# Recurrent layer in one block: scan units interleaved with the remaining projections, output tile by tile

## The diff under test

The two parts become one block of engine programs. TensorE projects the x blocks 0 to 4 first; after unit 0, 2, 4, 6 and 8 it projects x blocks 5 to 9, after unit 1, 3, 5, 7 and 9 gate blocks 0 to 4, and after units 10 to 14 gate blocks 5 to 9. ScalarE copies each projected block after the activations of the same unit, and gate blocks are copied raw, with their gelu applied five at a time ahead of groups three and four. VectorE convolves blocks 0 to 7 before the first scan, and blocks 8 and 9 after the scans of units 1 and 3. The projections share two PSUM banks instead of four (x) and two (gate), and the ring of weights has four places instead of six and three. Both input and output weights are laid out by the host so that each transfer is contiguous per partition. The output weights are loaded after the last projection, in `hT` and in the space of the weight ring. Four output tiles get the contributions of blocks 0 to 4 before the last group is done, and then each of blocks 5 to 9 as it is ready; tiles go by token tile first, the half of the columns second.

```diff
+    NBG = 5
+    RING = 4
     with ExitStack() as ctx:
-        m = Pool(nc, ctx, "rgi")
-        normbc = m.sb("normbc", [P, 5 * D])
-        hN = m.sb("hN", [P, 2, D])
-        W = m.sb("W", [P, RING, DC, P])
-        raw = m.sb("raw", [P, 2, RAWW])
+        m = Pool(nc, ctx, "rg")
+        XC = m.sb("XC", [P, RB, XCW])
+        G = m.sb("G", [P, RB, SEQ])
+        wg = m.sb("wg", [P, 4, RB, P])
+        hT = m.sb("hT", [P, DC, TOK])
+        A = m.sb("A", [P, NBG, XCW])
+        big = m.sb("big", [P, 2 * NBG * XCW])
+        Mm, IX = (
+            big[:, s * NBG * XCW : (s + 1) * NBG * XCW].rearrange("p (i t) -> p i t", i=NBG) for s in range(2)
+        )
+        normbc = big[:, 0 : 5 * D]
+        hN = big[:, 5 * D : 7 * D].rearrange("p (b d) -> p b d", b=2)
+        late = m.sb("late", [P, RING * D + 2 * RAWW])
+        W = late[:, 0 : RING * D].rearrange("p (r k n) -> p r k n", r=RING, k=DC)
+        raw = late[:, RING * D :].rearrange("p (b t) -> p b t", b=2)
+        flat = hT[:].rearrange("p c t -> p (c t)")
+        W_half = [x[:, 0 : RB * 512].rearrange("p (k n) -> p k n", k=RB) for x in (flat, late)]
+        g1 = flat[:, RB * 512 : RB * 512 + D]
+        scan_ctx = m.sb("scan_ctx", [P, 2, CTX])
+        back = m.sb("back", [P, 2, SEQ])
+        HF = m.sb("HF", [P, NBG, SEQ])
+        cl, cl2 = m.sb("cl", [P, 2, RB]), m.sb("cl2", [P, 2, RB])
+        ba, bx = m.sb("ba", [P, 2, RB]), m.sb("bx", [P, 2, RB])
         cw, cb = m.sb("cw", [P, RB, CONV]), m.sb("cb", [P, RB])
         lam = m.sb("lam", [P, 2, RB])
         e1, z, z2, poly = (m.sb(x, [P, 2, RB]) for x in ("e1", "z", "z2", "poly"))
-        TR = m.ps("TR", [P, 2, D])
-        MM = m.ps("MM", [P, 4, 512])
+        ps, psG = m.ps("ps", [P, 3, 2, 512]), m.ps("psG", [P, 2, 512])
+        TR = ps[:, 0:2, :, :].rearrange("p a b c -> p a (b c)")
+        out_banks = [ps[:, 0, 0, :], ps[:, 1, 0, :], ps[:, 2, 0, :], psG[:, 0, :]]
...
+        units = [(g * NBG + i, d) for g in range(RB // NBG) for d in range(2) for i in range(NBG)]
+        first = [("x", b) for b in range(NBG)]
+        follows = {}
+        for i in range(NBG):
+            follows[2 * i] = ("x", NBG + i)
+            follows[2 * i + 1] = ("g", i)
+            follows[2 * NBG + i] = ("g", NBG + i)
+        blocks = first + [follows[u] for u in range(3 * NBG)]
+        turn_of = {kb: n for n, kb in enumerate(blocks)}
+        jobs = [
+            (kind, b, part) for kind, b in blocks for part in ((0, 1) if kind == "x" else (1,))
+        ]
+        job_of = {j: n for n, j in enumerate(jobs)}
+        span = ((0, CTX), (CTX, TOK))
...
+                for n, (kind, b) in enumerate(blocks):
+                    if n >= RING:
+                        sp.wait_ge(block_done, n - RING + 1)
+                    src = io["rg_w_inT"][b + (RB if kind == "x" else 0)].rearrange("p (k n) -> p k n", k=DC)
+                    sp.dma_start(W[:, n % RING, :, :], src).then_inc(w_in[n % RING], 16)
+                    if n == RING - 1:
+                        sp.dma_start(wg[:], io["rg_gatesT"]).then_inc(wg_in, 16)
+                sp.wait_ge(block_done, len(blocks))
+                sp.dma_start(W_half[0], io["rg_w_outT"][0].rearrange("p (k n) -> p k n", k=RB)).then_inc(wout_in, 16)
+                sp.dma_start(g1, mod_dram[1, 1, 2].partition_broadcast(P)).then_inc(wout_in, 16)
+                sp.wait_ge(conv_done, RB)
+                sp.dma_start(W_half[1], io["rg_w_outT"][1].rearrange("p (k n) -> p k n", k=RB)).then_inc(wout_in, 16)
+            @block.tensor
+            def _(pe):
+                def project(kind, b):
+                    n = turn_of[kind, b]
+                    pe.wait_ge(w_in[n % RING], 16 * (n // RING + 1))
+                    for part in (0, 1) if kind == "x" else (1,):
+                        a0, a1 = span[part]
+                        job = job_of[kind, b, part]
+                        if job >= 2:
+                            pe.wait_ge(mm_free, job - 1)
+                        for k in range(DC):
+                            ins = nc.tensor.matmul(
+                                psG[:, job % 2, 0 : a1 - a0], W[:, n % RING, k, :], hT[:, k, a0:a1],
+                                start=(k == 0), stop=(k == DC - 1),
+                            )
+                        ins.then_inc(mm_ready, 1)
+                    pe.wait_ge(mm_ready, job + 1)
+                    pe.sem_inc(block_done, 1)
+                norm.tensor(nc, pe)
+                pe.wait_ge(norm.hT_ready, 2 * NT)
+                for kind, b in first:
+                    project(kind, b)
+                pe.wait_ge(wg_in, 16)
+                for u, (b, d) in enumerate(units):
+                    pe.wait_ge(conv_done, b + 1)
+                    for k in range(2):
+                        job = 2 * u + k
+                        if job >= 3:
+                            pe.wait_ge(ri_taken, job - 2)
+                        for h in range(2):
+                            ins = nc.tensor.matmul(
+                                ps[:, job % 3, h, 0:HALF], wg[:, 2 * k + d, b, :], XC[:, b, h * HALF : (h + 1) * HALF],
+                                start=True, stop=True,
+                            )
+                        ins.then_inc(ri_ready, 1)
+                    if u in follows:
+                        project(*follows[u])
+                pe.wait_ge(ri_taken, 2 * len(units))
+                pe.wait_ge(mm_free, len(jobs))
+                pe.wait_ge(wout_in, 16 * 3)
+                def output(n, k0, k1):
+                    t, h = n // 2, n % 2
+                    for k in range(k0, k1):
+                        if n < 4:
+                            pe.wait_ge(y_done, k + 1)
+                        ins = nc.tensor.matmul(
+                            out_banks[n % 4], G[:, k, t * P : (t + 1) * P], W_half[h][:, k, :],
+                            start=(k == 0), stop=(k == RB - 1),
+                        )
+                    return ins
+                for n in range(4):
+                    output(n, 0, NBG)
+                for n in range(2 * LT):
+                    if n >= 4:
+                        pe.wait_ge(x_done, n - 3)
+                    output(n, NBG if n < 4 else 0, RB).then_inc(out_ready, 1)
...
+                def take(kind, b):
+                    for part in (0, 1) if kind == "x" else (1,):
+                        job = job_of[kind, b, part]
+                        act.wait_ge(mm_ready, job + 1)
+                        if kind == "x":
+                            if b >= 2:
+                                act.wait_ge(conv_done, b - 1)
+                            r0, n = ((RAW_CTX, CTX), (RAW_LAT, SEQ))[part]
+                            nc.scalar.copy(raw[:, b % 2, r0 : r0 + n], psG[:, job % 2, 0:n]).then_inc(mm_free, 1)
+                        else:
+                            nc.scalar.copy(G[:, b, :], psG[:, job % 2, :]).then_inc(mm_free, 1)
+                def gelus(g):
+                    for b in range(g * NBG, (g + 1) * NBG):
+                        act.wait_ge(mm_free, job_of["g", b, 1] + 1)
+                        nc.scalar.activation(G[:, b, :], G[:, b, :], ACT.Gelu_apprx_tanh).then_inc(gelu_done, 1)
...
+                for kind, b in first:
+                    take(kind, b)
+                act.wait_ge(small_in, 16 * 5)
+                for g0 in range(0, len(units), NBG):
+                    if g0 >= 2 * NBG:
+                        gelus(g0 // NBG - 2)
...
+                        if u in follows:
+                            take(*follows[u])
...
+                for b in range(NBG + 3):
+                    convolve(b)
                 for u in range(len(units)):
                     scan(u)
+                    if u == 1:
+                        convolve(NBG + 3)
+                    if u == 3:
+                        convolve(NBG + 4)
                 tmp = scan_ctx[:].rearrange("p a b -> p (a b)")
+                dve.wait_ge(wout_in, 16 * 3)
                 for n in range(2 * LT):
-                    h, t = n // LT, n % LT
+                    t, h = n // 2, n % 2
...
+    w = inp["rg_w_in"][0].reshape(DC, P, 2 * RB, P)
+    io["rg_w_inT"] = f(w.transpose(2, 1, 0, 3).reshape(2 * RB, P, D))
+    w = inp["rg_w_out"][0].reshape(RB, P, 2, 512)
+    io["rg_w_outT"] = f(w.transpose(2, 1, 0, 3).reshape(2, P, RB * 512))
```

More of the change, by code:

```diff
@@ L1163, in rg_input_part @@
         w_in = [m.sem(f"w_in{r}") for r in range(RING)]
-        small_in, late_in = m.sem("small_in"), m.sem("late_in")
-        mm_ready, mm_free, conv_done, dve_step, e_ready = (
-            m.sem(x) for x in ("mm_ready", "mm_free", "conv_done", "dve_step", "e_ready")
-        )
-        block_done, zeros, abs_ready = m.sem("block_done"), m.sem("zeros"), m.sem("abs_ready")
+        small_in, wg_in, wout_in = m.sem("small_in"), m.sem("wg_in"), m.sem("wout_in")
+        mm_ready, mm_free, block_done, conv_done, dve_step, e_ready, zeros, abs_ready = (
+            m.sem(x)
```

(133 more changed lines are left out.)

16 lines of the change are left out of this document (1 added, 15 removed).

## What the kernel has to compute

```python
def mixer_rglru(h, hc, w_in, conv_w, conv_b, wa, ba, wx, bx, lam, w_out, need_ctx):
    z = h @ w_in
    zc = hc @ w_in
    gate, xr = z[..., :D_RNN], z[..., D_RNN:]
    gate_c, xr_c = zc[..., :D_RNN], zc[..., D_RNN:]
    xr = centred_dwconv(xr, conv_w, conv_b)
    xr_c = centred_dwconv(xr_c, conv_w, conv_b)
    for d in range(2):                       # forward and backward
        ac, uc = rglru_coeffs(xr_c, wa[d], ba[d], wx[d], bx[d], lam[d])
        # scan of the context, whose last state starts the latent scan
        al, ul = rglru_coeffs(xr, wa[d], ba[d], wx[d], bx[d], lam[d])
        ...
    y = (jax.nn.gelu(gate) * y_rec) @ w_out

def rglru_coeffs(xr, wa, ba, wx, bx, lam):   # per block of 128 channels
    r = sigmoid(xb @ wa + ba); i = sigmoid(xb @ wx + bx)
    log_a = -8 * r * softplus(-lam)
    return exp(log_a), sqrt(-expm1(2 * log_a)) * (i * xr)
```

## Where the time went without the edit

| | us |
|---|---|
| Median of three executions | 4291.94 |
| Profiled execution: its own time, span | 4295.2, 4293.4 |
| Recurrent layer, first instruction to last addition | 2531.36 to 2942.35 |
| First VectorE operation of scan group one | 2722.43 |
| Gate products of five units (40 instructions, L1341), from 2697.70 | 13.15 |
| ScalarE per group: table load and 5 exp, table load and 5 sqrt | 1.28 + 4.25, 1.28 + 3.79 |
| Granted TensorE clock, 2556.10 to 2672.00 | 0.96 |
| Granted TensorE clock, 2672.00 to 2904.00 | 0.87 |
| Granted TensorE clock, 2904.00 to 2935.00 | 1.00 |

### Its profile

The page is one execution under the profiler, slowest core; times in us unless marked ns, Lnnn a source line. Parts: engine busy times, 40 slices in busy tenths (PEclk is TensorE's granted clock), DMA queues, the critical chain, the costliest instruction groups (busy, mean ns, idle before and its releaser), DMA issues. The chain is left out here.

```text
span 4293.4 us, 44802 instructions
## 1 busy us (share of the span) xinstructions
PE 2815.9 (66%) x15696; PEld 1165.6 (27%) x15696; DVE 2599.5 (61%) x5783; ACT 1202.1 (28%) x3845; POOL 1596.1 (37%) x1324
## 2 busy tenths in 40 slices
PE   3698956766666666656655558866766566665554
PEld 0355533322222222222211125433332222221111
DVE  1227268876676676676664453553887666766544
ACT  0112133332222222222222220631333222222222
POOL 0000034445444444444444410431444444444443
PEclk8799978888877778888887779988898888788777
DMA  9510099999999999999999961115999999999998
GB/s 400 227 40 1 1 376 416 408 416 419 419 415 416 411 413 419 419 412 418 416 411 420 420 248 61 32 54 220 419 412 412 417 418 417 413 419 418 411 420 349
DMA packets 226706, 1465.34 MB, mean 341 GB/s; under 512 B 23632, under 2 KB 46416, under 8 KB 59184
## 3 DMA queue, kind: packets, MB, share of 16 engines
q0 software_dynamic: 184320, 1342.26, 75.8%
q1 hardware_dynamic: 42160, 120.22, 7.3%
HBM read 1460.19 MB, written 2.20 MB: 341 GB/s over the span
## 5 line engine op out<-in xcount | busy, mean ns | idle before, releaser
L1121 PE MATMUL peer_psY<-peer_UV,peer_diag 64*64 64x512 f32 x10240 | 1687.2, 788 | 1192.3 <-ACT peer_diag L851 1190.6
L794 POOL DMA_INDIRECT peer_UV<-in_peer_uv,peer_experts x1280 | 1510.3, 1180 | 2410.7 <-PE peer_psY L1121 1592.5
L1026 DVE CUSTOM_DVE_ANT_0 peer_UV<-peer_UV,peer_h 128x1024 f32<-128x1024 f32 x1280 | 1564.5, 1224 | 1004.7 <-DMA peer_UV<-in_peer_uv,peer_experts 1001.2
L1121 PEld LDWEIGHTS peer_psY<-peer_UV,peer_diag 64*64 64x64 f32 x10240 | 398.0, 160 | 2324.9 <-ACT peer_diag L851 1885.6
L833 ACT ACTIVATE peer_act_out<-peer_dots 128x2 f32<-128x2 f32 x640 | 130.4, 204 | 2094.8 <-DVE peer_dots L1026 2094.0
L851 ACT ACTIVATE peer_diag<-all_fold,peer_wgt 128x64 f32<-128x64 f32 x1280 | 375.4, 340 | 20.9
L1079 PEld LDWEIGHTS peer_psq<-peer_hT,peer_wq 128*128 128x128 f32 x2560 | 326.7, 211 | 113.0 <-issue 92.0
L1079 PE MATMUL peer_psq<-peer_hT,peer_wq 128*128 128x128 f32 x2560 | 341.9, 297 | 18.2 <-DMA peer_wq<-in_peer_wq 15.7
L841 ACT ACTIVATE peer_wgt<-peer_act_out,peer_gate 128x1 f32<-128x1 f32 x1280 | 307.0, 286 | 21.6 <-ACT peer_act_out L833 0.2
L1409 POOL TENSOR_TENSOR rgs_big<-rgs_big,rg_XC 128x772 f32<-128x772 f32 x20 | 41.9, 2097 | 227.7 <-ACT rgs_big L1385 227.7
L1259 PE MATMUL rgi_MM<-rg_hT,rgi_W 128*128 128x256 f32 (+1 forms) x320 | 108.0, 497 | 3.8 <-PE rgi_MM L1259 2.5
(11 more groups left out here) (189 smaller groups left out, 2319.0 us busy)
## 6 DMA issues: line engine op xcount, KB each, us to landing
mod_W<-in_mod_wT SPq DMA_DIRECT2D x24, 2048.0 KB, 23.2
peer_UV<-in_peer_uv,peer_experts POOLq DMA_INDIRECT x1280, 11.1
peer_wq<-in_peer_wq SPq DMA_DIRECT2D x2, 7168.0 KB, 26.9
rgi_W<-in_rg_w_in SPq DMA_DIRECT2D x10, 512.0 KB, 7.1
rgs_WG<-in_rg_w_in SPq DMA_DIRECT2D x10, 512.0 KB, 3.8
ab_WA<-in_ab_w_in SPq DMA_DIRECT2D x1, 4096.0 KB, 17.9
ab_WB<-in_ab_w_in SPq DMA_DIRECT2D x1, 4096.0 KB, 27.3
ab_WA<-in_ab_w_out SPq DMA_DIRECT2D x1, 4096.0 KB
```

The lines of the kernel that those rows point to most:

```text
L794: pool.indirect_dma_start(UV[:, g % RING, :], None, uv_tab, bass.IndirectOffsetOnAxis(ap=experts[:, j % 2, s : s + 1], axis=0)).then_inc(u ...
L1026: nc.vector.tensor_tensor_reduce(UV[:, r, 0:D], UV[:, r, 0:D], h[:, j % 2, :], 1.0, 0.0, ALU.mult, ALU.add, dots[:, g % DOTS : g % DOTS + ...
L1121: ins = nc.tensor.matmul(psY[held, j % 2, i, :], diag[rows, g % DIAGS, :], UV[rows, g % RING, D + PART * c : D + PART * c + PART], start=( ...
```

## A guess before measuring

The prediction took the recurrent layer as four pieces run one after another, with the output product alone at the end. 21 us from output, less 6 for late scans, plus about 5 from the clock: 20 us, to 4272 us, range 4258 to 4284.

## Measured

Change in run time: -0.15%.

The changed kernel takes 4285.24 us, median of 20 executions (4282.11 to 4289.23), beside 4291.43 us for the kernel before in the same session (20 executions, 4286.75 to 4296.77). The ratio is 0.9985, with a 95% interval of 0.9979 to 0.9992: a gain of about 6 us. The prediction was 4272 us, range 4258 to 4284.

What follows compares the result with a forecast made beforehand.

Steps and rivals of the forecast that it cites:

- the delay of scan group three: In group three, units and gate blocks alternate on TensorE; scans start about 57 us later instead of 44.7: 2810, 6 us late.
- a gain of 5 us from a higher TensorE clock: In the projections, a busier TensorE may keep its clock higher, giving about 5 us.
- Twenty of the 80 output products run early and four more as results come, a gain of 21 us: In the output product, 56 of 80 products remain after group four: 48 us instead of 69, a gain of 21 us.
- Group one's first scan near 2687 instead of 2722: Group one starts after five x blocks; its first scan can start near 2687 instead of 2722.
- Group two's first scan at 2754, the lead nearly gone: VectorE waits inside group two for x blocks 8 and 9; first scan at 2754, 6 us ahead of before.
- Groups three and four keep 37.6 and 27.8 us: In the last two scan groups, the old pace of 37.6 and 27.8 us stays, ending near 2876.
- Two gate blocks of 6.95 us ahead of the four groups: In the old recurrent layer, two gate blocks of 6.95 us follow the x blocks, before the scan groups.
- The way to slower: half the clock through the whole alternating stretch, 4307 us: TensorE's clock halves in the alternating stretch: five gate blocks at 13.9 us add 35 us, about 4307 us; slower: chance 0.06.

## Looking back

### Why the prediction was wrong

The changed kernel does the projections between the units of a scan pipeline instead of ahead of it, and starts the output product early. The 20 units run in four groups of five; TensorE makes a unit's gate products, ScalarE, GpSimd and VectorE follow, and the projections make the x blocks, from which the scans are computed, and the gate blocks, which multiply their results. The direction of the forecast was right, and the size was not: 20 us were forecast, and the medians show 6.2 us (9.1 in the pair of traces). The main cause of the measured outcome is this: the shorter output product gives 20.3 us while the scans, held up by projections which TensorE does between the units, end 11.2 us later and take over half of it back. With the early output products alone in the old kernel the time fell by 12.9 us; with the new structure but a late output it rose by 14.0 us.

Two steps failed: the delay of scan group three, put at 6 us and measured at 11.2, and a gain of 5 us from a higher TensorE clock, which did not come.

Point by point:

- *Twenty of the 80 output products run early and four more as results come, a gain of 21 us.* Right: the stretch from the last result to the last addition went from 72.2 to 51.9 us, 20.3 us less. Put back alone, the late output made that stretch 72.6 us again.
- *Group one's first scan near 2687 instead of 2722.* Right: 2687.56.
- *Group two's first scan at 2754, the lead nearly gone.* Right in the time: 2754.99. The forecast had VectorE wait inside group two for x blocks 8 and 9; in the trace both waits lie inside group one. TensorE projects these blocks behind units 6 and 8, and VectorE waits for them 10.8 and 13.8 us before it scans units 2 and 4; from group one to group two it took 67.4 us instead of 37.6.
- *Group three 57 us later, at 2810, 6 us late.* This step was mis-sized: 61.0 us, 2815.94, 11.2 us late. The mechanism is the one forecast, but the forecast gives the 57 us without its terms. The trace has these: 1.4 us from group two's first scan to the point where TensorE has to wait, 8.3 us of waiting for ScalarE's first sigmoid, 40.8 us for three and a half units and four gate blocks, and 10.4 us from the last block to the scan. Each undisturbed pair of unit and gate block took 10.01 us, where the rows gave 2.63 for the unit and 6.95 for the block; 0.30 of the difference is TensorE's wait for its own last result before the place of the block's weights is given back. Behind the 8.3 us wait, at a granted clock of 0.78, the half unit and the first block took 10.8 us, about 2.4 more than undisturbed. That these blocks set the distance was shown by leaving them out, which gave 44.7 us, the old distance, and 22.4 us less than before in all, and by moving two of them into group four with no work left out: 47.8 us, and 20.5 us less than before in all.
- *Groups three and four keep 37.6 and 27.8 us.* Right: 37.6 and 27.8.
- *Two gate blocks of 6.95 us ahead of the four groups.* This reading of the old kernel took a later pair. The pair ahead of the groups took 16.11 us, behind a wait of 9.46 us for its weights, with the granted clock at 0.50 until 2685.9 and at 1.00 after that. The forecast's times do not rest on it, but it had the cost that a wait leaves behind.
- *Plus about 5 us if a busier TensorE keeps its clock higher through the projections.* This term failed altogether, and with group three it makes up nearly the whole gap between 20 and 9.1. It named no row, and the table before had the clock at 0.96 in the projection already. In the changed kernel it was 1.00 from 2617 to 2677, where TensorE was busy for 58.9 of 60.2 us, but 0.92 in both groups after that, and 0.78 in the 10.9 us right behind group three's wait for a sigmoid. The projection was as long as priced: 2687 for the first scan had been worked out with the old pace of an x block and was met without any help from the clock.
- *The way to slower: half the clock through the whole alternating stretch, 4307 us.* It did not come: the first block after each wait ran partly at the lower clock (8.06 us instead of 7.03 for the gate block in group three), and the others at full pace.

What the prediction did not name is the 8.3 us for which TensorE stands still in group two and again in group three, in the middle of a unit, while the projections that limit the layer are behind it in its own program. With gate blocks 3 and 6 moved forward into these waits, and no work taken away, group three began 12.0 us earlier and the kernel took 19.8 us less than before. That this is the size forecast for the change itself is a coincidence.

A second wait stands in ScalarE's own order. In group three it had done the last unit's activations at 2800.4 and then waited 5.1 us for the last gate block, which the exponentials behind it do not need. How much of the delay would go if that copy stood behind the exponentials was not tested.

The difference between 9.1 us in the traces and 6.2 us in the medians is mostly that of the executions which were traced: the one of the kernel before took 4295.2 us, 3.8 above its median, and the one of the changed kernel 4286.18 us, 0.9 above its own; by the interval of the ratio, 0.9979 to 0.9992, the gain is 3.4 to 9.0 us, and the 9.1 us of the traces lie just above its upper end.

### What to carry to other kernels

Interleaving moves work from ahead of a pipeline into it, and helps only while the engine that does this work has room there: for each stage compare its pace without the moved work (here 44.7 us per group) with the sum of that engine's work and forced waits in it (here 1.4 + 8.3 + 40.8 us, and then 10.4 more for the stage's tail, 61.0 in all). An early first stage is no gain by itself; ask when the last stage that needs the moved work can begin. And where the limiting engine waits in program order for a slower partner, the work that stands behind the wait, and does not depend on it, belongs in front of it.

### What the runs showed of the hardware

A short wait can cost TensorE more than a longer one. In the changed kernel half a unit and a gate block, about 8.4 us undisturbed, took 10.8 us after a wait of 8.3 us: the block alone 8.06 us instead of 7.03. With most of that wait filled, the same work took 1.59 and 10.11 us after a wait of 2.6 us. The windows view of the kernel with the wait filled, before, in and behind this place (columns as above, the granted clock third from the end):

```profile
core 0: us, PE busy (x) PEld busy (x) DVE busy (x) ACT busy (x) POOL busy (x), PEclk, DMA share, GB/s
2738.10:2752.80 14.70, 14.14 (x33) 5.80 (x31) 5.48 (x3) 13.96 (x18) 7.90 (x5) 1.00 0.12 36
2752.80:2769.30 16.50, 13.23 (x24) 5.40 (x24) 16.15 (x14) 7.30 (x9) 7.86 (x4) 0.79 0.00 0
2772.20:2779.30 7.10, 7.08 (x17) 2.85 (x15) 6.91 (x7) 1.73 (x2) 1.88 (x1) 1.00 0.00 0
```

The granted clock falls from 1.00 to 0.79 and is back at 1.00 a few microseconds later, so part of the stretch ran at 1.2 instead of 2.4 GHz. TensorE had been busy almost without a break up to 2754.4, and did only four instructions, 1.59 us, in the next 4.8 us. Narrower windows show where the slow stretch lay. In the filled kernel the granted clock was 1.00 from 2754.4 to 2758.2 and 0.50 from 2758.6 to 2765.0, where TensorE was busy for 5.8 of 6.4 us. In the changed kernel it was 0.50 from 2759.5 to 2769.2, the longer stretch, but up to 2764.7 TensorE was idle, and only the remaining 4.5 us slowed work down. So the longer wait hid half of its slow stretch in idle time. This is one place in one trace of each kernel.

The Trainium skill, page "TensorE: Matmul & The Clock Gate", section "What's actually happening", says that the slow state is the default and that activity releases it, with two states of 1.2 and 2.4 GHz. The traces agree: the granted clock stands at 0.50 or 1.00 in the narrow windows above, it falls after TensorE has idled, and it rises again while TensorE works. A wait is thus paid for again in the products behind it, with 8.06 and 10.11 us where an undisturbed block takes 7.03.

VectorE's operations with two inputs from SBUF take much longer while GpSimd multiplies: the first operation of a scan (L1402, 128x772) takes 2.48 to 2.50 us in these rows of the changed kernel, each starting while GpSimd is in its five products of 10.9 us, and 0.95 us where GpSimd is idle. The Trainium skill, page "SBUF — State Buffer", section "Who interferes with whom", says that a VectorE instruction with two SBUF inputs contends with a GpSimd instruction that reads SBUF; the trace agrees, with those 2.5 us beside 0.95. It did not decide the outcome here: the distance with the gate blocks left out is the old one to a tenth of a microsecond.
